# GpSimd in place of VectorE for the activation block sums of the down stages

**Profile.** The page is one execution under the profiler, slowest core; times in us unless marked ns, Lnnn a source line. Parts: engine busy times, 40 slices in busy tenths (PEclk is TensorE's granted clock), DMA queues, the critical chain, the costliest instruction groups (busy, mean ns, idle before and its releaser), DMA issues.

```text
span 1689.0 us, 25876 instructions
## 1 busy us (share of the span) xinstructions
PE 1644.4 (97%) x10408; PEld 1421.5 (84%) x10408; DVE 941.6 (56%) x1969; ACT 328.3 (19%) x725; POOL 69.9 (4%) x86
## 2 busy tenths in 40 slices
PE   8999999999999999999999999999999999999998
PEld 6758888889978867888899786788879998788898
DVE  6545354546766413665767577456655683434455
ACT  3241210000142102100001322422213141222200
POOL 0000000000000000194000000000000000000000
PEclk9999999999999999999999999999999999999999
DMA  6445478875654674676654233244544503444455
GB/s 230 141 138 185 141 236 302 293 251 195 218 175 150 223 228 140 223 232 235 201 181 159 87 123 102 87 137 151 153 124 167 181 3 114 137 150 150 152 173 187
DMA packets 79895, 289.42 MB, mean 171 GB/s; under 512 B 8992, under 2 KB 10016, under 8 KB 79264
## 3 DMA queue, kind: packets, MB, share of 16 engines
q1 hardware_dynamic: 79776, 287.76, 51.5%
HBM read 286.68 MB, written 1.05 MB: 170 GB/s over the span
## 4 chain that ended last, share of the span: by engine, by line
PE 91%; DVE 5%; DMA 1%; ACT 1%; issue 1%; SPq 0%; DVEq 0%; ACTq 0%
PE acc L444 54%; PE acc L575 14%; PE acc L535 4%; PE acc L1056 3%; PE acc L499 2%; PE acc L520 1%; PE acc L454 1%; PE score L1021 1%; PE acc L1035 1%; PE acc L673 1%; PE score L697 1%; PE score L653 1%; DMA ring<-stream 1%; PE acc L996 1%; PE acc L724 1%
## 5 line engine op out<-in xcount | busy, mean ns | idle before, releaser
L444 PE MATMUL acc<-H,ring 128*128 128x256 f32 x3504 | 768.3, 380 | 10.2 <-DVE H L1643 3.0
L444 PEld LDWEIGHTS acc<-H,ring 128*128 128x128 f32 x3504 | 663.9, 190 | 111.0 <-issue 14.4
L444 PE MATMUL acc<-big,ring 128*128 128x256 f32 x880 | 192.1, 379 | 0.9 <-PE acc L444 0.9
L444 PEld LDWEIGHTS acc<-big,ring 128*128 128x128 f32 x880 | 166.9, 190 | 24.6 <-issue 2.0
L1890 DVE SCALAR_TENSOR_TENSOR bT<-bT,cond 128x1024 f32<-128x1024 f32 x58 | 75.7, 1305 | 74.6 <-DMA bT<-ada_in 70.6
L2107 DVE SCALAR_TENSOR_TENSOR pair<-acc,cols,pair 128x255 f32<-128x255 f32 x84 | 40.6, 483 | 119.8 <-ACT pair L1277 116.1
L1680 DVE TENSOR_TENSOR probs_t<-ring 128x512 f32<-128x512 f32 (+1 forms) x96 | 62.2, 647 | 61.4 <-PE acc L575 54.5
L575 PE MATMUL acc<-FFN,ring 128*128 128x128 f32 x760 | 93.8, 276 | 0.2 <-DMA ring<-stream 0.2
L575 PEld LDWEIGHTS acc<-FFN,ring 128*128 128x128 f32 x760 | 89.1, 192 | 1.0 <-issue 0.8
L1277 ACT ACTIVATE pair<-acc,cols 128x256 f32<-128x256 f32 x84 | 47.1, 563 | 172.8 <-PE acc L444 172.8
L1257 ACT ACTIVATE pair<-acc 128x256 f32<-128x256 f32 x42 | 16.1, 382 | 263.3 <-PE acc L444 256.8
(11 more groups left out here) (491 smaller groups left out, 1907.4 us busy)
## 6 DMA issues: line engine op xcount, KB each, us to landing
ring<-stream SPq DMA_DIRECT2D x440, 512.0 KB, 3.6
bT<-ada_in SPq DMA_DIRECT2D x70, 512.0 KB, 4.5
big<-ada_in SPq DMA_DIRECT2D x26, 512.0 KB, 4.5
big<-ssm_in SPq DMA_DIRECT2D x2, 1024.0 KB, 5.8
cols<-cols_in SPq DMA_DIRECT2D x1, 1165.5 KB, 9.2
X<-x_in SPq DMA_DIRECT2D x4, 256.0 KB, 5.0
MEM<-mem_in SPq DMA_DIRECT2D x1, 1024.0 KB, 11.9
y_out<-X SPq DMA_DIRECT2D x8, 128.0 KB, 3.7
```

The lines of the kernel that those rows point to most:

```text
L444: mm = nc.tensor.matmul(dst, w[:, k * cols_per:(k + 1) * cols_per], r, start=first and n == 0, stop=last and n == len(src) - 1)
```

**Timings so far.**

| what | before |
|---|---|
| median time | 1691.75 us (three runs, 1691.16 to 1692.87) |
| profiled execution, its own time | 1690.74 us |
| its span | 1689.0 us |
| granted TensorE clock, mean | 0.998 |
| TensorE busy | 1644.4 us (97%) |
| VectorE busy | 941.6 us (56%) |
| ScalarE busy | 328.3 us (19%) |
| GpSimd busy | 69.9 us (4%), 86 instructions |
| chain that ended last | TensorE 91%, VectorE 5%, DMA 1%, ScalarE 1% |
| HBM | 170 GB/s over the span |

**Task.**

```python
def swiglu(h, w_gate_up, w_down):                       # layers 0 and 1
    g, u = jnp.split(h @ w_gate_up, 2, axis=-1)
    return (jax.nn.silu(g) * u) @ w_down

def conv_ffn(h, w_up, conv_w, conv_b, w_down):          # layers 2 and 3
    up = h @ w_up
    up = lax.conv_general_dilated(
        up, conv_w[:, None, :], window_strides=(1,), padding=[(CONV_W - 1, 0)],
        dimension_numbers=('NWC', 'WIO', 'NWC'), feature_group_count=2 * D_FF_2) + conv_b
    val, gate = jnp.split(up, 2, axis=-1)
    return (jax.nn.silu(gate) * val) @ w_down
```

**Change tried.**

`sum_mids` moves from VectorE's program to GpSimd's, as the same four subtractions on the same buffers with the same order among them. GpSimd waits for the `FFN` tiles of the chunk by `ffn_mid`. In GpSimd's program the sums of layer 0 stand before the table of angles, those of layers 1 and 2 after it, the clearing of the two buffers after layer 2's third chunk, and layer 3's sums last. VectorE no longer waits for `s5_angle` in layer 1, since the order of GpSimd's program now keeps that table whole. The wait of TensorE is unchanged.

```diff
@@ -1535,6 +1535,21 @@
             turns_hi, turns_lo = small[:, 7 * 32:8 * 32], small[:, 13 * 32:14 * 32]
             half = STATE_TILES * CHUNKS
             whole, r = chunk_tab[:, 0:half], chunk_tab[:, half:2 * half]
+
+            def sum_mids(i, c):
+
+                pool.wait_ge(ffn_mid, 2 + 22 * i + min(8 * c + 8, KF))
+                (b11, b12), (b21, b22) = mid_blocks(c)
+                t2, t3, t4 = (home[:, 0:P * DOWN_TILES[c]].rearrange("p (k t) -> p k t", t=HALF)
+                              for home in mid_sum_homes(i, c))
+                own(g.tensor_tensor(t3, b22, b12, ALU.subtract))
+                own(g.tensor_tensor(b12, b12, b11, ALU.subtract))
+                own(g.tensor_tensor(t2, b22, b12, ALU.subtract))
+                own(g.tensor_tensor(t4, b21, t2, ALU.subtract))
+                pool.sem_inc(mid_sums, 1)
+
+            for c in range(3):
+                sum_mids(0, c)
             pool.wait_ge(s5_turns, 1)
             for st in range(STATE_TILES):
                 ins = g.tensor_scalar(r[:, st * CHUNKS:(st + 1) * CHUNKS], time, turns_hi[:, st:st + 1], None, ALU.mult)
@@ -1552,10 +1567,15 @@
             for q in quarters:
                 own(g.tensor_scalar(r[:, q], r[:, q], 0.5, -0.5, ALU.min, ALU.max))
             pool.sem_inc(s5_angle, 1)
+            for i in (1, 2):
+                for c in range(3):
+                    sum_mids(i, c)
             pool.wait_ge(s5_kernels, 1)
             own(g.memset(V, 0.0))
             own(g.memset(late[:], 0.0))
             pool.sem_inc(s5_cleared, 1)
+            for c in range(3):
+                sum_mids(3, c)
 
 
         @block.vector
@@ -1679,19 +1699,6 @@
                         dve.wait_ge(weight_sums_used, sum_uses(name, n - 1, e))
                     v.tensor_tensor(dst, x, y, op).then_inc(weight_sums, 1)
                     dve.wait_ge(weight_sums, 4 * d + e + 1)
-
-            def sum_mids(i, c):
-
-                if i == 1 and c == 1:
-                    dve.wait_ge(s5_angle, 1)
-                (b11, b12), (b21, b22) = mid_blocks(c)
-                t2, t3, t4 = (home[:, 0:P * DOWN_TILES[c]].rearrange("p (k t) -> p k t", t=HALF)
-                              for home in mid_sum_homes(i, c))
-                own(v.tensor_tensor(t3, b22, b12, ALU.subtract))
-                own(v.tensor_tensor(b12, b12, b11, ALU.subtract))
-                own(v.tensor_tensor(t2, b22, b12, ALU.subtract))
-                own(v.tensor_tensor(t4, b21, t2, ALU.subtract))
-                dve.sem_inc(mid_sums, 1)
 
             def halves(ap):
                 return ap.rearrange("p (q t) -> p q t", t=HALF)
@@ -2066,10 +2073,7 @@
                     v.tensor_tensor(at(FFN, k), at(pair, k % 2), up, ALU.mult).then_inc(acc_free, 2)
                     dve.wait_ge(acc_free, k * 2 + (4 + TILE0[name] + 2))
                     dve.sem_inc(ffn_mid, 1)
-                    if k in (8, 16):
-                        sum_mids(layer, k // 8 - 1)
                 sum_weights(f"down{layer}", 0)
-                sum_mids(layer, 2)
                 ada_rows_of(layer)
                 if layer:
                     shift_columns(0, 0, gained_in_late)
@@ -2114,10 +2118,7 @@
                     dve.wait_ge(silu_done, k + (44 + (8 if layer else 0) + 22 * layer + 1))
                     own(v.tensor_tensor(at(FFN, k), at(pair, 2 * (k % 2)), at(pair, 2 * (k % 2) + 1), ALU.mult))
                     dve.sem_inc(ffn_mid, 1)
-                    if k in (8, 16):
-                        sum_mids(layer + 2, k // 8 - 1)
                 sum_weights(f"down{layer + 2}", 0)
-                sum_mids(layer + 2, 2)
                 paired_residual(f"down{layer + 2}", lambda k: mod_col(layer, 5, k))
                 if s5:
                     own(v.memset(probs[:, 0:4 * S].rearrange("p (q c) -> p q c", c=CHUNKS)[:, :, 0:1], 0.0))
```

**Outcome.** The edit hardly moved the run time (+0.4%).

The changed kernel takes 1699.14 us (median of six, 1696.48 to 1701.20); the kernel before, measured beside it, 1691.45 us (median of six). The ratio is 1.004 with a 95% interval of 1.0025 to 1.0056: slower by 0.4%, some 7 us. Forecast were 1692.6 us and no difference.

The account below looks back on a forecast made before the run. TensorE, busy 97% of the span, was taken to bound the kernel. Nothing off the path and 2 x 0.6 us on made +1.2 us; the forecast was 1692.6 us, range 1690.3 to 1696.5.

Parts of the forecast that it names:

- taking the subtractions off VectorE removes nothing from the path: Down stages: 48 subtractions, about 30 us, leave VectorE, but TensorE never waits for activation sums, so 0 us gained.
- GpSimd is in time with the sums: Layer 3's last chunk: 5.3 us on GpSimd, sums there at about 1621, 6 us before TensorE wants them.
- The way that I named as the strongest to a slower end: GpSimd's half-tile subtractions at 4 us each, not 1.3: third chunk 4 us late in layers 2 and 3, about 1701 us.
- the one cost is the two engines side by side: Down-stage starts, layers 2 and 3: GpSimd's third chunk runs beside VectorE's first weight sums and slows them; +1.2 us in all.
- in 0 and 1 the row products hide it: Layers 0 and 1: row products ahead of the down stage hide the stretched weight sums, so no cost there.
- The price of it: Four weight sums of 0.71 us stretch to about 1.0, ending 1.2 us later; some 0.6 us reach TensorE in each layer.

**Why the prediction was wrong.**

It forecast no measurable difference: +1.2 us and a time of 1692.6 us (which is 0.85 and not 1.2 above the median before of 1691.75). The kernel became 7 us slower, twice (ratios 1.004 and 1.0045, both intervals clear of 1).

The main cause: at the start of the down stages of layers 2 and 3 TensorE stands and waits for four sums of weight blocks that VectorE can make only once the last activation tile is done, and the change starts four GpSimd subtractions at the same instant. Each weight sum then takes 1.37 to 1.47 us and not 0.69, and TensorE loses 2.3 us in each of the two stages, 4.6 in all. The rest, some 2 us, is a lower granted clock, in its two profiles at other places of the span; the cause of that is open. These four in each of layers 2 and 3 make the sums of the third of three chunks of activations. With only these 8 of the 48 subtractions on GpSimd the kernel took 1699.7 us; with the 40 others there and these 8 on VectorE 1692.3, the time of the kernel before in the same call; with all 48 on GpSimd and these 8 held back until the four weight sums were made, 1694.6 (ratio 1.0007, interval 0.9998 to 1.0016).

- *That taking the subtractions off VectorE removes nothing from the path.* Right. With all 48 left out the kernel took 1691.1 us, ratio 0.9994 with 1 inside its interval, though VectorE was 32 us less busy.
- *That GpSimd is in time with the sums.* Right. I estimated 5.3 us for the third chunk; it took 5.2 (1622.3 to 1627.5), and TensorE first used it 9 us later. The way that I named as the strongest to a slower end, slow subtractions, did not occur: they took 1.0 to 1.33 us each at 384 columns.
- *That the one cost is the two engines side by side, in layers 2 and 3, and that in 0 and 1 the row products hide it.* The mechanism and the places were right: in layers 0 and 1 the weight sums are stretched as much and TensorE does not wait.
- *The price of it: VectorE slower by a factor of 1.46 beside GpSimd, so about 1.0 us for each weight sum and 0.6 us lost in each stage.* This is the step that failed. The factor came from two VectorE operations of 1024 columns, of 2.05 and 1.40 us, of which the second was taken as undisturbed; but it ran beside another GpSimd operation too, and undisturbed ones of that width took 1.23 in the same kernel. And the extra is not a factor of the duration: a VectorE operation of 1.23 us got 0.95 to 1.1 longer beside subtractions of 512 columns, one of 0.69 got 0.68 longer beside those of 384. It is one turn of GpSimd for each VectorE operation, and once they are in step about 0.3 us less than the GpSimd operation takes alone or ahead of VectorE's (1.27 us at 512 columns, 1.00 at 384). So the short weight sums double. Four times 0.7 is 2.8 us, TensorE has 0.6 us of slack in them (it takes one sum in 0.9 us, VectorE makes one in 0.71), and 2.2 remain. The term was 0.6 us where 2.2 to 2.3 were measured, 1.2 where 4.6 were in the sum. Even the factor from the undisturbed 1.23, 2.05 / 1.23 = 1.67, would have given an estimate of only 1.3 us in each stage.
- *The clock was not in the sum at all.* The mean granted clock was 0.9962 over eleven executions of the changed kernel and 0.9972 over 36 of the kernel before; (1 - clock) x time makes that some 1.7 of the 6.5 us between their means, and some 5 are left for the waits. A wait at this place can bring the clock down: with no GpSimd operation moved but VectorE's activation sums put ahead of its weight sums, TensorE waits 2.5 us more in each stage, and the profile shows the lower clock right behind both waits. Eight products take 1.9 us there and not 1.06, and each stage costs 4.1 us. That it was so in the changed kernel is not shown: in its two profiles the clock stayed at 1.00 behind all four waits, the longest of which was 1.7 us, and its slow stretches stand elsewhere.

The Trainium skill, "SBUF — State Buffer", section "Who interferes with whom", says that a VectorE instruction with two inputs in SBUF contends with a GpSimd instruction that reads SBUF, and not with one that only writes it, and calls the ports that they share an exclusive lock. The traces agree on which operations collide: weight sums from two SBUF tiles took 1.37 us beside subtractions and 0.69 beside GpSimd's clearing of a buffer, and VectorE's operations on a PSUM bank and one SBUF tile stayed at 0.48 us beside subtractions. They agree that the engines take turns, which makes the cost an addend and not a factor. The turn is shorter than GpSimd's whole recorded operation by the 0.3 us above, so by whole durations the price would have come out too high.

What stays open is what lowers the clock in the changed kernel. The kernel with the third chunk held back had a mean clock of 0.9960 (11 executions), as low as the changed kernel's, without any longer wait at these places in its trace. The three kernels with the third chunk of layers 2 and 3 on GpSimd have 0.9954 to 0.9962; the kernel before, the one with that chunk back on VectorE and the one without sums have 0.9972 to 0.9975. So the lower clock goes with that chunk on GpSimd, with or without the waits, and no run shows how.

**What to carry to other kernels.**

Before moving work to GpSimd, look at what VectorE does at the moment when the moved work becomes ready: both are often released by the same event, and that is where TensorE tends to wait. Price a collision as one GpSimd turn for each VectorE operation with two SBUF inputs, not as a share of its time (here 0.7 us beside subtractions of 384 columns, 0.95 to 1.1 beside 512), and take the undisturbed duration from a row where GpSimd is idle. If the moved work has slack, let it wait for the semaphore of the urgent work: here that one wait gave back all but about 1 us by the ratio, an excess that the interval does not set apart from none.

**What was unexpected of the hardware.**

- VectorE and GpSimd take turns, one operation each: 128x512 additions on VectorE and 128x384 subtractions on GpSimd both came every 1.41 us, while they took 0.73 us (VectorE, alone, with its gap) and a first one on GpSimd 1.00 us. GpSimd pays too: its subtractions of 512 columns took 1.27 us beside an idle VectorE and 2.13 beside operations of 1024 columns.
- Waits of 2.6 and 3.4 us in a TensorE that is otherwise 97% busy were each followed by about 3.4 us at 1.2 GHz, which cost 1.6 us; one of 1.7 us was followed by it in one profile and not in two others. In that one the slow stretch cost only 0.6 us, because TensorE had to wait for VectorE there in any case.
- The rest of the low clock comes at the same few places of the span, near 712, 1247 and 1355 us, in some kernels' traces and not in others.
